# Another PSUM bank order, another engine for squares and another order of the last rows in a hybrid encoder block on eight cores

## What was changed

The v product of pairs 6 to 13 goes to bank 3, outside the three banks taken in turn. In the pairs 14 and 15 the four products and v go round four banks, not three, with other waits. All squares of slice 2 move to ScalarE (four were on GpSimd), and of slice 1 two of the four on VectorE. In the first row tile the gates of unit 8 come before the row squares on ScalarE. In the last rows y of tiles 14 and 15, and a square, stand elsewhere in the order, and tile 15 uses other banks.

```diff
-            def x_squares_g(s):
-                for k in range(4, 8):
...
-                    pool.tensor_tensor(out=hT[s][:, k, :], in0=xT[s % 2][:, k, :], in1=xT[s % 2][:, k, :],
-                                       op=ALU.mult).then_inc(g_xsq, 1)
...
-                if p == 0:
-                    x_squares_g(2)
...
-            x_squares(1, range(0, 4))
+            x_squares(1, (0, 1, 2, 3, 4, 6))
...
-            x_squares(2, range(0, 4))
+            x_squares(2, range(0, 8))
...
+                if t == 0:
+                    sum_gates(8)
                 y_squares(t)
-                sum_gates(8 + 2 * t)
+                if t >= 1:
+                    sum_gates(8 + 2 * t)
...
+            y_square(15, 0)
             row_gates(12)
-            y_square(15, 0)
...
-            for k in range(4, 8):
-                if k % 2 == 0:
-                    dve.wait_ge(d_x[1][k // 2], 16)
+            for k in (5, 7):
+                dve.wait_ge(d_x[1][k // 2], 16)
                 dve.tensor_tensor(out=hT[1][:, k, :], in0=xT[1][:, k, :], in1=xT[1][:, k, :],
                                   op=ALU.mult).then_inc(v_xsq, 1)
...
-                copy_v(G0, 0 if hh < 8 else bk[1])
+                copy_v(G0, 0 if hh < 8 else 3)
...
                 pe.wait_ge(d_wbqk, 16)
-                pe.wait_ge(v_v, G0)
+                if p == 6:
+                    pe.wait_ge(v_v, G0)
+                else:
+                    pe.wait_ge(a_f, j0)
...
                 scores(G0)
-                pe.wait_ge(a_f, j0 + 1)
-                v_rows(G0, bk[1])
+                if p == 6:
+                    pe.wait_ge(a_q, 16)
+                pe.wait_ge(v_v, G0)
+                v_rows(G0, 3)
...
                 pe.wait_ge(v_v, G0 + 1)
-                v_rows(G1, bk[1])
+                v_rows(G1, 3)
...
                     if n % 8 == 0:
                         pe.wait_ge(g_oT, 16 + 4 * (s + 1))
-                    if n >= 1:
-                        if after_v:
-                            pe.wait_ge(v_ya, n)
-                        else:
-                            pe.wait_ge(a_zb, n)
+                    if n == 0:
+                        pe.wait_ge(v_v, 28)
+                    elif n < 8 and not after_v:
+                        pe.wait_ge(a_za, n)
+                    else:
+                        pe.wait_ge(a_zb, n)
...
-                if after_v:
+                if n >= 8 or after_v:
+                    if n >= 1:
+                        pe.wait_ge(v_yb, n)
+                else:
+                    pe.wait_ge(v_ya, n)
+                mm_acc(bankf(bu[2]), [(Wa[:, k, fc], oT[s][:, k, :]) for k in range(4)]).then_inc(p_oa, 1)
+                if n >= 8:
+                    pe.wait_ge(a_za, n + 1)
+                elif after_v:
                     pe.wait_ge(v_v, 28 + 2 * (n // 4) + (n % 4) // 2 + 1)
-                elif n >= 1:
+                else:
                     pe.wait_ge(v_yb, n)
-                mm_acc(bankf(bu[2]), [(Wa[:, k, fc], oT[s][:, k, :]) for k in range(4)]).then_inc(p_oa, 1)
-                pe.wait_ge(a_za, n + 1)
                 mm_acc(bankf(bu[3]), [(Wb[:, k, fc], oT[4 + s][:, k, :]) for k in range(4)]).then_inc(p_ob, 1)
...
-            y_proj(14, (a_gt, 2 * 11 + 1), (0,))
+            y_proj(14, (a_gt, 2 * 11 + 1))
             x1_cols(12)
-            y_proj(14, (a_gt, 2 * 11 + 1), (1,))
+            y_proj(15, None, (0,))
             gate_proj(12, (v_yn, 2 * 12 + 1))
-            y_proj(15, (v_yn, 2 * 13 + 1), (0,))
             x1_cols(13)
-            y_proj(15, (v_yn, 2 * 13 + 1), (1,))
+            y_proj(15, (v_yn, 2 * 13), (1,))
             x1_cols(14)
...
     if n < 8:
-        return (2 + [1, 5, 10, 14][n % 4] + q) % 3
+        return (2 + 18 * (n // 4) + [1, 5, 10, 14][n % 4] + q) % 4
     return (2 + 4 * (n - 8) + q) % 3
...
+def v_bank(G):
+    return (2 + 18 * ((G - 28) // 2) + 9 * (G % 2)) % 4
...
-    return {12: (5, 6), 13: (0, 1), 14: (3, 4), 15: (0, 1)}[t] if t > 11 else (3, 4)
+    return {12: (5, 6), 13: (0, 1), 14: (3, 4), 15: (2, 0)}[t] if t > 11 else (3, 4)
```

More of the change, by code:

```diff
@@ L215, in build_nc @@
             sem(n) for n in ("g_const", "v_lbd", "a_lbt", "v_c", "a_lnc", "v_const", "v_s0")]
-        v_xsq, g_xsq = sem("v_xsq"), sem("g_xsq")
+        v_xsq = sem("v_xsq")
         a_xsq, p_ssq, a_xln, a_xrs, v_hT = [sem(n) for n in ("a_xsq", "p_ssq", "a_xln", "a_xrs", "v_hT")]
@@ L431, in _ @@
             pool.dma_start(out=wup, in_=wup_d).then_inc(d_wup, 16)
-            def x_squares_g(s):
-                for k in range(4, 8):
-                    if k % 2 == 0:
-                        pool.wait_ge(d_x[s][k // 2], 16)
-                    pool.tensor_tensor(out=hT[s][:, k, :], in0=xT[s % 2][:, k, :], in1=xT[s % 2][:, k, :],
-                                       op=ALU.mult).then_inc(g_xsq, 1)
             for p in range(0, 14):
@@ L1083, in _ @@
                 mask_scores(G1)
-                copy_v(G1, 1 if hh < 8 else bk[1])
+                copy_v(G1, 1 if hh < 8 else 3)
                 if hh < 8:
@@ L1111, in _ @@
                 mask_scores(G0)
-                copy_v(G0, 2)
+                copy_v(G0, v_bank(G0))
                 weigh(n0)
@@ L1117, in _ @@
                 mask_scores(G1)
-                copy_v(G1, (2 + 9) % 3)
+                copy_v(G1, v_bank(G1))
                 weigh(n0 + 2)
@@ L1226, in x_sums @@
                 for k in range(8):
[L1227 to L1230, removed]
+                    if s == 1 and k in (5, 7):
+                        pe.wait_ge(v_xsq, (k - 3) // 2)
+                    elif s == 1 and k == 6:
+                        pe.wait_ge(a_xsq, 8 + 6)
                     else:
-                        pe.wait_ge(a_xsq, (0, 8, 12, 16)[s] + k + 1)
+                        pe.wait_ge(a_xsq, (0, 8, 14, 22)[s] + k + 1)
                     ins = pe.matmul(bankf(3 if s == 3 else 7), lhsT=ones, rhs=hT[s][:, k, :], start=(k == 0), stop=(k == 7))
@@ L1480, in unit @@
                         pe.wait_ge(g_oT, 16 + 4 * (s + 1))
-                    if n >= 1:
-                        if after_v:
-                            pe.wait_ge(v_ya, n)
-                        else:
-                            pe.wait_ge(a_zb, n)
+                    if n == 0:
[4 more added lines that the diff above has]
+                        pe.wait_ge(a_zb, n)
                     mm_acc(bankf(bu[0]), [(Wza[:, fb, k, :], hT[s][:, k, :]) for k in range(8)]).then_inc(p_za, 1)
                 if 1 in products:
-                    if n >= 1:
-                        if after_v:
-                            pe.wait_ge(v_yb, n)
-                        else:
+                    if n >= 8 or after_v:
+                        if n >= 1:
                             pe.wait_ge(v_ya, n)
+                    else:
+                        pe.wait_ge(a_zb, n)
                     mm_acc(bankf(bu[1]), [(Wzb[:, fb, k, :], hT[s][:, k, :]) for k in range(8)]).then_inc(p_zb, 1)
@@ L1508, in _ @@
                 if p == 14:
-                    pe.wait_ge(v_v, 28)
+                    pe.wait_ge(a_f, 24)
                 else:
-                    pe.wait_ge(a_zb, 4)
-                v_rows(G0, 2)
+                    pe.wait_ge(a_za, 4)
+                v_rows(G0, v_bank(G0))
                 scores(G0)
@@ L1520, in _ @@
                 scores(G1)
-                pe.wait_ge(a_zb, n0 + 2)
-                v_rows(G1, (2 + 9) % 3)
+                pe.wait_ge(a_za, n0 + 2)
+                v_rows(G1, v_bank(G1))
                 unit(n0 + 2, True)
```

## The computation

```python
h = rms_norm(x, norm_pre)
qA, fA, iA, gA, qB, kB, vB, gB, aB, zA, zB = split(h @ w_in)
forget = lb + (1 - lb) * sigmoid(fA)                       # branch A
o_a = gated_linear_attention_chunked(silu(qA) * 128**-0.5, 1 - forget, iA, log(forget))
o_a = head_rms_norm(o_a) * silu(gA)
log_alpha = log_sigmoid(aB @ w_gla_up + b_gla) / 16        # branch B
o_b = gated_linear_attention_chunked(qB * 64**-0.5, kB, vB, log_alpha)
o_b = head_rms_norm(o_b) * silu(gB)
y = sigmoid(zA) * (o_a @ w_branch_a) + sigmoid(zB) * (o_b @ w_branch_b)
x = x + rms_norm(y @ w_out, norm_post)
e = rms_norm(p @ w_ple, norm_ple)
out = x + sigmoid(x @ w_ple_gate) * e
```

## The kernel as it stood

| what | before |
|---|---|
| three executions | 595.35, 596.74, 623.3 us (median 596.74) |
| the profiled execution | 594.86 us; span 593.3 us on its slowest core |
| TensorE busy | 554.5 us, 93% of the span |
| VectorE, ScalarE, GpSimd busy | 356.4, 348.9, 189.6 us |
| TensorE busy, 65 to 100 us | 33.47 of 35 |
| TensorE busy, 160 to 275 us (second half) | 111.89 of 115 |
| TensorE busy, 275 to 345 us (last pairs, first row) | 65.47 of 70 |
| TensorE busy, 360 to 545 us (rows) | 185.00 of 185 |
| VectorE and TensorE busy, 566 to 582 us (last rows) | 12.04 and 15.02 of 16 |

### Its profile

The page is one execution under the profiler, slowest core; times in us unless marked ns, Lnnn a source line. Parts: engine busy times, 40 slices in busy tenths (PEclk is TensorE's granted clock), DMA queues, the critical chain, the costliest instruction groups (busy, mean ns, idle before and its releaser), DMA issues.

```text
span 593.3 us, 10690 instructions; the slowest of 8 cores (590.1 to 593.3 us)
## 1 busy us (share of the span) xinstructions
PE 554.5 (93%) x2918; PEld 251.0 (42%) x2918; DVE 356.4 (60%) x612; ACT 348.9 (59%) x592; POOL 189.6 (32%) x190
## 2 busy tenths in 40 slices
PE   2869899999999999999999899999999999999986
PEld 0324344444444444444444344444444444444443
DVE  0467986987878776657334127444544546555567
ACT  5459798787777778888252534343443334444373
POOL 2010502343345443325232434233233343233110
PEclk9979899999999999999999999999999999999999
DMA  7987811049313574501922922315332143322523
GB/s 168 143 195 182 229 10 11 18 60 172 52 64 88 126 159 77 95 21 25 152 46 59 179 66 67 72 40 107 90 88 79 45 74 89 89 59 67 134 86 118
DMA packets 38888, 54.93 MB, mean 93 GB/s; under 512 B 27440, under 2 KB 28080, under 8 KB 37296
## 3 DMA queue, kind: packets, MB, share of 16 engines
q1 hardware_dynamic: 35088, 36.79, 23.9%
q0 software_dynamic: 3744, 17.47, 18.9%
HBM read 57.03 MB, written 8.39 MB: 110 GB/s over the span
## 4 chain that ended last, share of the span: by engine, by line
PE 74%; DMA 9%; issue 6%; DVE 4%; ACT 4%; SPq 1%; POOL 1%; DVEq 0%; ACTq 0%; POOLq 0%
PE bank L1220 50%; PE bank L1251 16%; DMA WAv<-w_A 3%; DMA xT<-xT 3%; DMA WAq<-w_A 2%; PE bank L1296 1%; PE bank L1282 1%; DVE yo L1141 1%; PE bank L1302 1%; PE bank L1268 1%; SPq L283 1%; PE bank L1233 1%; DMA ktA<-kT 1%; DMA x1T<-x1b 1%; PE bank L1315 1%
## 5 line engine op out<-in xcount | busy, mean ns | idle before, releaser
L422 POOL TENSOR_TENSOR ypT<-ta,tb 128x512 bf16<-128x512 f32 x32 | 41.0, 1281 | 95.0 <-DVE tb L1104 94.9
L1220 PE MATMUL bank<-hT,Wza 128*128 128x512 bf16 x256 | 60.5, 379 | 0.3 <-issue 0.3
L383 POOL TENSOR_TENSOR U<-Gst,dec 128x512 bf16<-128x512 f32 (+1 forms) x30 | 25.7, 858 | 108.8 <-DVE Gst L994 94.7
L1220 PE MATMUL bank<-hT,Wzb 128*128 128x512 bf16 x256 | 60.5, 379 | 0.0
L1220 PE MATMUL bank<-Wg,x1T 128*128 128x512 bf16 (+1 forms) x264 | 57.7, 372 | 0.7 <-DMA x1T<-x1b 0.7
L1220 PE MATMUL bank<-Wout,ypT 128*128 128x512 bf16 x256 | 57.9, 379 | 0.0
L1101 DVE TENSOR_TENSOR ta<-ta,bank 128x512 f32<-128x512 f32 x32 | 21.9, 685 | 51.8 <-PE bank L1220 43.1
L838 ACT ACTIVATE tg<-bank 128x512 f32<-128x512 f32 x31 | 18.5, 596 | 50.9 <-PE bank L1220 50.7
L1220 PEld LDWEIGHTS bank<-Wg,x1T 128*128 128x128 bf16 x264 | 25.6, 98 | 30.3 <-issue 1.7
L1220 PEld LDWEIGHTS bank<-hT,Wzb 128*128 128x128 bf16 x256 | 25.1, 98 | 30.2
L1220 PEld LDWEIGHTS bank<-Wout,ypT 128*128 128x128 bf16 x256 | 24.8, 98 | 30.0 <-issue 0.8
(11 more groups left out here) (150 smaller groups left out, 1136.1 us busy)
## 6 DMA issues: line engine op xcount, KB each, us to landing
xT<-xT SPq DMA_DIRECT2D x16, 512.0 KB, 7.7
xC<-x SPq DMA_DIRECT2D x16, 512.0 KB, 5.7
out<-yo SPq DMA_DIRECT2D x12, 512.0 KB, 3.8
stage<-w_ab SPq DMA_DIRECT2D x8, 512.0 KB, 4.4
Wza<-w_z POOLq DMA_DIRECT2D x2, 1024.0 KB, 9.9
Wzb<-w_z POOLq DMA_DIRECT2D x2, 1024.0 KB, 9.4
Wout<-w_out POOLq DMA_DIRECT2D x2, 1024.0 KB, 13.8
Wg<-w_g POOLq DMA_DIRECT2D x2, 1024.0 KB, 18.1
```

The costliest lines, as they stand in the source:

```text
L383: pool.tensor_tensor(out=U[G % 2][:, 0:nb, :], in0=Gst[:, 0:nb, :], in1=dec[S % 2][:, 0:nb, tt:tt + 1].to_broadcast([128, nb, 128]), op=AL ...
L422: pool.tensor_tensor(out=ypT[s % 2][:, fb, :], in0=ta[n % 2], in1=tb[n % 2], op=ALU.add).then_inc(g_yp, 1)
L1220: ins = pe.matmul(out, lhsT=l, rhs=r, start=(i == 0), stop=(i == n - 1))
```

## A guess before measuring

TensorE was taken to bound the kernel, busy for 554.5 of 593.3 us, so only waits could be won. 1.5 + 2.1 + 0.4 + 1.0 = 5.0 us off some 596.5 gave 591.5 us, range 588.5 to 595.0.

## On the chip

New time over old: 0.9924, so faster.

The changed kernel takes 590.8 us (median of six executions, 590.44 to 593.05). Its ratio to the kernel before is 0.9924, with a 95% interval of 0.9910 to 0.9937: 0.76% faster, or 4.5 us of 595. (Half of the six executions of the kernel before were disturbed, 611.71 to 639.57 us; the ratio leaves them out, and the plain median of 604.23 us says nothing on the change.) The forecast was 591.5 us, a gain of 5.0 us. The total fits; its parts do not all fit.

The account below looks back on a forecast made before the run.

Parts of the forecast that it names:

- the step for v: Second half: v product off the K projection's bank ends the wait on ScalarE's copy of K, 2.0 us; 1.5 us counted.
- the four banks of the units in the last pairs: Last pairs: the fourth product no longer waits for its own unit's first gate; two waits of 1.03 us counted, 2.1 us.
- The gates ahead of the row squares: First row tile: the 2.03 us gate wait goes, a new wait of about 1.6 us on VectorE's multiply comes; 0.4 us stays.
- The squares: Early slices: ScalarE does GpSimd's four squares sooner, so eight sums take about 1.9 us, not 2.99; about 1.0 us.
- the risk: Four more ScalarE squares in slice 2 delay decays and later gates by 2.2 us, ending at 598 us; no separate chance.
- The last rows: Last rows: TensorE's 2.2 us waits shrink, but the end hangs on VectorE, whose order doesn't change; 0 us.

## Looking back

### Why the prediction was right in its total and wrong in the step for v

**The main cause, which the prediction had right.** The gain of 4.5 us comes above all, with 2.4 us, from the four banks of the units in the last pairs. With three banks the fourth product of a unit reused the bank of its first, so that it waited for ScalarE to read the first gate, which in the first unit of each of the two pairs stood behind a table load of 1.28 us. Before (TensorE, then ScalarE):

```profile
280.89 1.03 PE L1220 MATMUL bank<-oTa,Wa 128*128 128x512 bf16 x4
282.95 1.02 PE L1220 MATMUL bank<-oTb,Wb 128*128 128x512 bf16 x4 [1.03 <-ACT ta L763]
...
280.91 1.28 ACT L763 ACT_TABLE_LOAD   x1
```

and after:

```profile
280.49 1.03 PE L1212 MATMUL bank<-oTa,Wa 128*128 128x512 bf16 x4
281.35 1.03 PE L1212 MATMUL bank<-oTb,Wb 128*128 128x512 bf16 x4
```

With four banks it waits for an engine's read that is already done. Forecast 2.1 us, two of these waits; the four banks alone, with nothing else changed, shortened their stretch (first unit product to first output projection) from 57.63 to 55.26 us on every core, left the others as they were to within 0.2 us, and gave a ratio of 0.9957 (0.9943 to 0.9972), more than half of the whole 0.76%. The forecast was 0.3 us short because the idle time in the row understates the loss: the two products start 2.06 us apart before and 0.86 after, so each wait cost 1.20 us and not 1.03. Records of products overlap, and a wait shows only past the overlap.

**The step that failed: v in a bank of its own.** The prediction took 1.5 us for the wait on ScalarE's copy of K in the second half (2.0 us in six waits). The wait went and nothing was won: the second half (pairs 6 to 13, first low-rank product to first unit product) takes 117.3 to 117.5 us with the bank of its own and, with v alone put back into the three banks, the same. The chain of work that ended last tells why. Before, from 178 us on:

```profile
178.40 0.61 ACT tf L601
179.01 0.24 issue
179.25 1.89 PE bank L1220 x8
181.14 1.73 PE bank L1251 x8
182.87 0.22 PE bank L1268
```

and after:

```profile
178.03 0.61 ACT tf L591
178.64 0.02 issue
178.65 1.28 ACT L595
...
179.95 0.70 ACT lf L595
...
181.36 0.68 ACT rstd L634
182.03 0.14 issue
182.17 0.38 PE bank L1260
```

Before, ScalarE's copy of K (`tf`) released TensorE's v product. After, v no longer waits for it, but on the same engine a table load of 1.28 us, two steps of the decay (`lf`), and the logarithm `rstd` follow that copy, and TensorE's next row sum (the last row of both: the sum of the squared outputs, by a product with ones) needs that logarithm. TensorE left the chain at one place and met it again two groups of products later. The listed waits show 2.0 us gone on the copy of K and only 0.9 come on the logarithm, again because records overlap. Counted by the starts of TensorE's products on the slowest core, each against the usual distance of the same two neighbours (an estimate from the rows of the traces), the v products lost 2.8 us before and 0.1 after, the row sums 0.1 and 1.9, and the products of masked scores with v, which wait for VectorE's copy of v, 1.2 and 2.5: all of it came back. That ScalarE's chain holds up the pair, and not the one wait that showed, is shown by the run that left the SiLU out of the gates of branch B, and with it the table loads: ScalarE's busy time from 160 to 275 us fell from 91.3 to 72.7 us, and the second half from 117.4 to 113.7 us. (The 18.6 us less brought only 3.7; TensorE was then busy for 113.3 of the 115 us.) The prediction said that "ScalarE's chain follows closely", and took off a quarter for it; the next meeting with the chain should have been looked up: in pair 6 before, the logarithm ended at 168.44 us, only 0.2 us ahead of the row sum at 168.65.

On such a load the Trainium skill, page "ScalarE: Activation LUTs", section "What ACT_TABLE_LOAD costs", states about 1283 ns for the load and about 1380 ns more for a drain, 2.66 us for every switch. The load agrees, with 1.28 us here. The drain doesn't show: the load starts 0.01 us behind the copy, and the next activation starts 0.02 us behind the load (178.65 + 1.28 = 179.93, then 179.95).

**The gates ahead of the row squares: right, mechanism and size.** In the first row tile ScalarE's gates of unit 8 now come before its row squares. Forecast 2.03 us won on the first gate and 1.6 lost to a new wait on VectorE's multiply, 0.4 in all; measured a new wait of 1.68 us and 0.35 us off the stretch from the first output projection to the first row gate product (22.64 to 22.29). With the multiply placed ahead of the row scaling on VectorE as well, the stretch fell to 20.45 us on all cores. So VectorE's fixed order, and no lack of its time, took the gain back: in the changed kernel it stood idle for 8.51 us ahead of the row scaling's first step.

**The squares: mis-sized, and how much stays is open.** Forecast 1.0 us for slice 2's squares on ScalarE. The total doesn't resolve it (ratio 0.9929 with the squares alone put back, 0.9924 for the whole change, intervals of 0.0013 either way). On the four cores that reach their first state late, one of which makes the time, the stretch from that state to the second half averages 97.6 us with the old squares and 97.1 with the new, a sign of about 0.5 us; single cores scatter by 2 us, and the other four show no gain. On the slowest core the run with the old squares waited 1.30 us on GpSimd's squares, which the changed kernel does not, but of that 0.81 us came back as longer waits on the gates (2.43 us for 1.62). ScalarE has four more squares to do ahead of these gates; that this is why they come later is argued from the order and not shown alone. The prediction named this way as the risk and left it out of the sum.

**The last rows: mis-sized.** Forecast 0, since the end hangs on VectorE, whose order doesn't change; measured 0.4 us (first row gate product to TensorE's last: 230.4 to 230.0 us, and 230.4 again with the old order of the last rows put back). VectorE did set the row scalings: from the first of the four to the last it takes 16.3 us in both kernels (561.98 to 578.25, and 558.09 to 574.37). But behind the last one it waited for ScalarE's gates before (0.41 and 0.17 us) and not after, as these came earlier: to its last addition 12.5 us before (578.25 to 590.79) and 12.1 after (574.37 to 586.50).

**The sum.** Forecast 1.5 + 2.1 + 0.4 + 1.0 + 0 = 5.0 us. By the stages that all cores agree on, 2.4 + 0.35 + 0.4, less 0.2 by which the second half got longer (117.2 to 117.4 us), some 3 us, and perhaps 0.5 for the squares; by the clock 4.5 us, interval 3.7 to 5.4. So the total came near by luck: the miss of 1.5 us was partly made good by two terms taken too small, and the rest by time that the prediction had not named. The 591.5 us were also counted from 596.5 us, where the kernel before takes some 595. In the two profiled executions TensorE's last product on the slowest core comes 4.3 us earlier: 0.65 us up to the second half, -0.24 in it, 2.37 in the units, 0.34 in the first row tile and 1.16 in the rows, of which 0.74 is a wait on a DMA that only the two slowest cores of that execution had. Whether the change had to do with that wait, and how much of the median gain lies ahead of the second half, whose start differs by some 3 us from core to core, stays open.

### What to carry to other kernels

In the second half here a removed wait was worth the distance to the next wait on the same releaser's chain, not its own length: follow the engine that released it some steps further and look where the waiting engine meets it again. When work is moved ahead on one in-order engine, look at what it pushes back and at what stands behind that on the next engine; here one more swap on VectorE turned 0.35 us into 2.2. And where the stages of a kernel lie one behind the other, compare their lengths over all cores: here most repeated to 0.1 us, and showed a part of 0.4 us that the whole time can't. Measure a wait by the starts of the instructions around it, since overlapping records hide part of it.

### What the runs showed of the hardware

GpSimd's squares also slowed VectorE. While they ran (60.06 to 66.02 us before), a subtraction of 128x512 and a copy of 128x8 on VectorE took:

```profile
62.84 1.28 DVE L942 TENSOR_TENSOR lf<-cE 128x512 f32<-128x512 f32 x1
64.04 1.00 DVE L905 COPY cs<-cE 128x8 f32<-128x8 f32 x1
```

and with the squares on ScalarE:

```profile
61.94 0.69 DVE L935 TENSOR_TENSOR lf<-cE 128x512 f32<-128x512 f32 x1
62.55 0.17 DVE L898 COPY cs<-cE 128x8 f32<-128x8 f32 x1
```

So the same two instructions took 0.59 and 0.83 us longer beside GpSimd, which the prediction had not counted. The Trainium skill, page "SBUF — State Buffer", section "SBUF: two separate sides", states that VectorE and GpSimd share one pair of ports under an exclusive lock, taken by a GpSimd operation or by a VectorE operation of certain kinds (one with two SBUF inputs among them), whichever starts first, and that the other waits for the whole instruction. The trace agrees: the squares took 1.04 to 2.02 us on GpSimd and the delays are shorter than one of them. A scan on VectorE that started at 61.52 us, 0.03 us ahead of a square, kept its 1.21 us, and that square was the one of 2.02.

The other surprise: in every trace one core of each pair (0 and 1, 2 and 3, 4 and 5, 6 and 7) reaches its first state 1 to 5 us after the other, and which one it is changes from run to run (cores 0, 2, 4 and 7 before; 0, 3, 5 and 7 after). The slowest core, which makes the time, is one of these late ones in every trace. Why one is late was not tried.
